# Block compression: which operand of the first layer stays in TensorE's array

## What was changed

The first layer's operands trade places: for each of the 16 slices the 62 columns of blocks are loaded into the array, and the slice's 256 weight columns move through. The result has blocks on 62 partitions and hidden units along the free axis. VectorE copies it to a new tile, hid_tok, and TensorE turns it in two transposes back to hidden units on partitions. One filling chunk now stands between the first layer and the transposes, and one between the transposes and the second layer, for keys and values alike; none stands behind the second layer any more. The number of chunks in this stretch stays at four. The sum for the norm of the compressed keys moves behind the values' first layer and its chunk. ScalarE starts the load of the values' weights once hid_tok of the keys is copied, and VectorE finishes the keys' norm between the values' gelu argument and their tanh.

```diff
--- before.py
+++ after.py
@@ -260,6 +260,7 @@
             pe_in = in_a("pe_in", [P, 2, 16])
             hid = in_a("hid", [P, 2, 64])
             hid2 = in_a("hid2", [P, 2, 64])
+            hid_tok = in_a("hid_tok", [2 * NCMP, CMP_H])
             kcn = in_a("kcn", [P, 2 * NCMP])
             vct = in_a("vct", [NCMP, 2, HD])
             gate_tok = in_a("gate_tok", [P, NT, 24])
@@ -901,11 +902,20 @@
                 pe.wait_ge(*nth("cw1_in", 16 * (v + 1)))
                 pe.wait_ge(*nth("blocks_ready", 2 * v + 2))
                 b = job_bank()
+                for j in range(16):
+                    last = nc.tensor.matmul(b[0:2 * NCMP, 0:CMP_H], cmp_blocks[v][:, j, :, :].rearrange("p g b -> p (g b)"),
+                                            cw1[:, j, :], start=(j == 0), stop=(j == 15))
+                last.then_inc(sem("nsa_job"), 1)
+                fill()
+                if v:
+                    pe.wait_ge(*nth("head_sq", 7))
+                    nc.tensor.matmul(bank[0][:, 0:2 * NCMP], head_ones, sq[:, 0, 0:2 * NCMP], start=True, stop=True)\
+                        .then_inc(sem("head_sum"), 1)
+                pe.wait_ge(*nth("nsa_read", 14 + 3 * v))
+                b = job_bank()
                 for h in range(2):
-                    for j in range(16):
-                        last = nc.tensor.matmul(b[:, h * 64:h * 64 + 2 * NCMP], cw1[:, j, h * P:(h + 1) * P],
-                                                cmp_blocks[v][:, j, :, :], start=(j == 0), stop=(j == 15),
-                                                skip_group_check=True)
+                    last = nc.tensor.transpose(b[:, h * 64:h * 64 + 2 * NCMP], hid_tok[:, h * P:(h + 1) * P],
+                                               ident[0:2 * NCMP, 0:2 * NCMP])
                 last.then_inc(sem("nsa_job"), 1)
                 fill()
                 pe.wait_ge(*nth("gelu", v + 1))
@@ -915,10 +925,6 @@
                         last = nc.tensor.matmul(b[:, 0:2 * NCMP], cw2[:, 0, h, :], hid[:, h, 0:2 * NCMP],
                                                 start=(h == 0), stop=(h == 1))
                     last.then_inc(sem("nsa_job"), 1)
-                    fill()
-                    pe.wait_ge(*nth("head_sq", 7))
-                    nc.tensor.matmul(bank[0][:, 0:2 * NCMP], head_ones, sq[:, 0, 0:2 * NCMP], start=True, stop=True)\
-                        .then_inc(sem("head_sum"), 1)
                 else:
                     for g in range(2):
                         for h in range(2):
@@ -926,8 +932,7 @@
                                                     cw2[:, 1, h, 0:HD], start=(h == 0), stop=(h == 1),
                                                     skip_group_check=True)
                     last.then_inc(sem("nsa_job"), 1)
-            fill()
-            pe.wait_ge(*nth("nsa_read", 17))
+            pe.wait_ge(*nth("nsa_read", 19))
             pe.wait_ge(*nth("kc_normed", 1))
 
             def nsa_scores(n, g, unit, ahead=None):
@@ -1602,17 +1607,16 @@
                     act.dma_start(bias_dram.ap(), rv[:, :]).then_inc(sem("bias_out"), 16)
             head_rms(5)
             fill_out(5)
+            act.wait_ge(*nth("nsa_read", 14))
+            act.dma_start(cw1[:, :, :], cmp_w1[1].rearrange("(j p) n -> p j n", p=P)).then_inc(sem("cw1_in"), 16)
+            fill_out()
             for v in range(2):
                 act.wait_ge(*nth("gelu_arg", v + 1))
                 nc.scalar.activation(hid2[:, :, 0:2 * NCMP], hid2[:, :, 0:2 * NCMP], ACT.Tanh, scale=math.sqrt(2.0 / math.pi))\
                     .then_inc(sem("gelu_tanh"), 1)
                 if v == 0:
 
-                    act.dma_start(cw1[:, :, :], cmp_w1[1].rearrange("(j p) n -> p j n", p=P))\
-                        .then_inc(sem("cw1_in"), 16)
-                    fill_out()
-
-                    act.wait_ge(*nth("nsa_read", 15))
+                    act.wait_ge(*nth("nsa_read", 16))
                     nc.scalar.activation(sq[:, 0, 0:2 * NCMP], kcn[:, :], ACT.Square).then_inc(sem("head_sq"), 1)
                     head_rms(6, 2 * NCMP)
                     fill_out()
@@ -2220,6 +2224,8 @@
             for v in range(2):
 
                 w = 2 * NCMP
+                nc.vector.tensor_copy(hid_tok[:, :], job_bank()[0:w, 0:CMP_H]).then_inc(sem("nsa_read"), 1)
+                mix_shifted(8 if v == 0 else 11)
                 b = job_bank()[:, 0:2 * 64].rearrange("p (h c) -> p h c", h=2)
                 nc.vector.tensor_copy(hid[:, :, 0:w], b[:, :, 0:w]).then_inc(sem("nsa_read"), 1)
                 dve.wait_ge(*nth("nsa_read", job[0]))
@@ -2227,19 +2233,19 @@
                 link(nc.vector.tensor_tensor(t, x, x, ALU.mult))
                 link(nc.vector.scalar_tensor_tensor(t, t, 0.044715, x, ALU.mult, ALU.mult))
                 nc.vector.tensor_tensor(t, t, x, ALU.add).then_inc(sem("gelu_arg"), 1)
-                mix_shifted(8 if v == 0 else 11)
                 if v == 0:
                     mix_shifted(9)
+                else:
+                    dve.wait_ge(*nth("head_rstd", 7))
+                    link(nc.vector.tensor_tensor(kcn[:, :], kcn[:, :], tmp[:, 0, 0:w], ALU.mult))
+                    nc.vector.tensor_scalar(kcn[:, :], kcn[:, :], param("k_norm"), -HD ** -0.5, ALU.mult, ALU.mult)\
+                        .then_inc(sem("kc_normed"), 1)
                 dve.wait_ge(*nth("gelu_tanh", v + 1))
                 link(nc.vector.scalar_tensor_tensor(t, t, 1.0, x, ALU.add, ALU.mult))
                 nc.vector.tensor_scalar(x, t, 0.5, None, ALU.mult).then_inc(sem("gelu"), 1)
                 dve.wait_ge(*nth("gelu", v + 1))
                 if v == 0:
                     nc.vector.tensor_copy(kcn[:, :], job_bank()[:, 0:w]).then_inc(sem("nsa_read"), 1)
-                    dve.wait_ge(*nth("head_rstd", 7))
-                    link(nc.vector.tensor_tensor(kcn[:, :], kcn[:, :], tmp[:, 0, 0:w], ALU.mult))
-                    nc.vector.tensor_scalar(kcn[:, :], kcn[:, :], param("k_norm"), -HD ** -0.5, ALU.mult, ALU.mult)\
-                        .then_inc(sem("kc_normed"), 1)
                     mix_shifted(10)
                 else:
                     nc.vector.tensor_copy(vct[:, :, :].rearrange("n g d -> n (g d)"), job_bank()[0:NCMP, 0:2 * HD])\
```

## The program it belongs to

```python
def compress_blocks(kv, pe, w1, w2):
    b, s, g, dh = kv.shape                       # 1, 512, 2, 64
    chunks = kv.reshape(b, s // CMP_STRIDE, CMP_STRIDE, g, dh)
    n_cmp = s // CMP_STRIDE - CMP_SPAN + 1       # 31 blocks of 32 tokens
    blocks = jnp.concatenate([chunks[:, i:i + n_cmp] for i in range(CMP_SPAN)], axis=2)
    blocks = blocks + pe[None, None, :, None, :]
    flat = blocks.transpose(0, 1, 3, 2, 4).reshape(b, n_cmp, g, CMP_BLOCK * dh)
    return jax.nn.gelu(flat @ w1) @ w2           # 2048 -> 256 -> 64
...
    kc = rmsnorm(compress_blocks(k_c, cmp_pe_k, cmp_w1_k, cmp_w2_k), k_norm_g)
    vc = compress_blocks(v_c, cmp_pe_v, cmp_w1_v, cmp_w2_v)
```

## The kernel as it stood

| what | value |
|---|---|
| median of 3 executions | 1886.91 us (1884.79 to 2291.43) |
| the profiled execution | 1884.94 us |
| its span | 1883.1 us |
| mean granted TensorE clock | 0.993 |
| TensorE busy | 1814.9 us, 96% of the span |
| GpSimd busy | 1261.1 us, 67% |
| VectorE busy | 777.7 us, 41% |
| ScalarE busy | 440.3 us, 23% |
| TensorE's share of the chain that ended last | 91% |

### Profiler output for the unedited kernel

How to read it: one execution, slowest core, us unless ns; L and a number is a source line. 1 busy time by engine, 2 the same in 40 slices (tenths; PEclk the granted TensorE clock), 3 DMA queues, 4 the chain that set the end, 5 groups by cost and what they waited for, 6 DMA issues and landing times.

```text
span 1883.1 us, 29288 instructions
## 1 busy us (share of the span) xinstructions
PE 1814.9 (96%) x11437; PEld 1440.8 (77%) x11437; DVE 777.7 (41%) x1389; ACT 440.3 (23%) x893; POOL 1261.1 (67%) x621
## 2 busy tenths in 40 slices
PE   8999999989899999999999999998879999999998
PEld 6888888866577888888787876666767878888887
DVE  3333351057566333300445344415646355555201
ACT  3000001034522000000322255544424132112000
POOL 6888887855168888878595542233375867777774
PEclk9999999999999999999999999999999999999999
DMA  4222333221022222333342441140024323333331
GB/s 164 99 100 90 105 92 94 94 94 68 12 89 89 101 100 91 93 96 100 126 174 102 156 133 63 46 157 14 4 111 156 100 78 100 97 92 98 93 95 62
DMA packets 59787, 180.32 MB, mean 96 GB/s; under 512 B 7043, under 2 KB 13955, under 8 KB 58796
## 3 DMA queue, kind: packets, MB, share of 16 engines
q1 hardware_dynamic: 50140, 165.83, 26.6%
q10 hardware_dynamic: 9552, 13.13, 2.0%
HBM read 165.81 MB, written 13.13 MB: 95 GB/s over the span
## 4 chain that ended last, share of the span: by engine, by line
PE 91%; DVE 4%; ACT 2%; issue 2%; DMA 0%; SPq 0%; ACTq 0%; DVEq 0%
PE bank L560 25%; PE bank L562 25%; PE bank L561 25%; PE bank L971 1%; PE bank L999 1%; PE bank L944 1%; PE bank L1160 1%; PE bank L649 1%; PE bank L906 1%; PE bank L1132 1%; PE bank L578 1%; PE bank L579 1%; PE bank L582 1%; PE bank L1145 0%; DMA x_tok<-x_dram 0%
## 5 line engine op out<-in xcount | busy, mean ns | idle before, releaser
L468 POOL TENSOR_TENSOR w_hi<-w_raw,one 128x1024 fp32r<-128x1024 f32 (+1 forms) x279 | 526.8, 1888 | 484.8 <-PE bank L562 419.0
L470 POOL TENSOR_TENSOR w_lo<-w_raw,w_hi 128x1024 fp32r<-128x1024 f32 (+1 forms) x279 | 683.2, 2449 | 21.9
L560 PE MATMUL bank<-h_hi,w_hi 128*128 128x512 f32 x1392 | 556.9, 400 | 5.9 <-DVE h_lo L1932 2.3
L562 PE MATMUL bank<-h_hi,w_lo 128*128 128x512 f32 x1392 | 542.5, 390 | 0.0
L561 PE MATMUL bank<-h_lo,w_hi 128*128 128x512 f32 x1392 | 542.5, 390 | 0.0
L560 PEld LDWEIGHTS bank<-h_hi,w_hi 128*128 128x128 f32 x1392 | 261.5, 188 | 71.1 <-issue 11.0
L561 PEld LDWEIGHTS bank<-h_lo,w_hi 128*128 128x128 f32 x1392 | 261.7, 188 | 59.9 <-issue 7.2
L562 PEld LDWEIGHTS bank<-h_hi,w_lo 128*128 128x128 f32 x1392 | 261.6, 188 | 55.1
L560 PE MATMUL bank<-a_hi,w_hi 128*128 128x512 f32 x528 | 205.5, 389 | 0.0
L562 PE MATMUL bank<-a_hi,w_lo 128*128 128x512 f32 x528 | 205.4, 389 | 0.0
L561 PE MATMUL bank<-a_lo,w_hi 128*128 128x512 f32 x528 | 205.4, 389 | 0.0
(11 more groups left out here) (388 smaller groups left out, 2207.3 us busy)
## 6 DMA issues: line engine op xcount, KB each, us to landing
w_raw<-w_ffn_gu_dram SPq DMA_DIRECT2D x88, 512.0 KB, 3.2
w_raw<-w_conv_up_dram SPq DMA_DIRECT2D x44, 512.0 KB, 3.5
w_raw<-w_ffn_down_dram SPq DMA_DIRECT2D x32, 448.0 KB, 3.2
w_raw<-w_ffn_down_dram SPq DMA_DIRECT2D x16, 512.0 KB, 3.5
w_raw<-w_out_dram SPq DMA_DIRECT2D x16, 512.0 KB, 3.5
w_raw<-w_gates_dram SPq DMA_DIRECT2D x16, 512.0 KB, 3.6
w_raw<-w_rwkv_dram SPq DMA_DIRECT2D x14, 512.0 KB, 3.4
w_raw<-w_conv_down_dram SPq DMA_DIRECT2D x16, 448.0 KB, 3.3
```

Of the source, the lines that this page charges most:

```text
L468: nc.gpsimd.tensor_tensor(w_hi[:, s, 0:width], raw, one[:, 0:1].to_broadcast([P, width]), ALU.mult).then_inc(sem("w_rounded"), 1)
L470: nc.gpsimd.tensor_tensor(w_lo[:, s, 0:width], raw, w_hi[:, s, 0:width].bitcast(F32), ALU.subtract).then_inc(sem("w_split"), 1)
L560: nc.tensor.matmul(dst, hi, rhs_hi[:, k, :], start=start and k == k0, stop=False)
L562: last = nc.tensor.matmul(dst, lo, rhs_hi[:, k, :], start=False, stop=stop and k == k1 - 1)
```

## On the chip

The edit cost 0.8% of the run time.

| | before | after |
|---|---|---|
| median time, 6 executions each | 1883.91 us | 1899.28 us |
| lowest to highest | 1880.78 to 2291.43 us | 1896.98 to 1902.71 us |
| profiled execution | 1884.94 us | 1902.71 us |
| its span | 1883.1 us | 1900.8 us |
| mean granted TensorE clock | 0.993 | 0.990 |

The change makes the kernel slower by 0.8%: the ratio of the times is 1.008, with a 95% interval of 1.0069 to 1.0091, or some 15 us; the one execution of 2291.43 us is left out of it.

What follows compares the result with a forecast made beforehand. TensorE was taken to bound the stretch of some 40 us. Swap savings and transposes came out even, and the late table added 6 us to 1886: 1892 us, 0.3% slower, range 1886 to 1897.

Steps and rivals of the forecast that it cites:

- the late table: First scores: distance table's load follows values' tanh with no filling left; masking starts 6.5 us later, TensorE mostly idle; plus 6 us.
- the operand swap is even: First layers: 32 records take about 6.9 us, saving 0.2 to 0.5 us each; transposes with hand-overs, 0.3 us each, cancel it.
- filling chunks keep TensorE fed: Stretch of some 40 us: while VectorE and ScalarE work at the gelu, filling chunks keep TensorE busy, so it bounds the stretch.
- by my count at about 1091.5 us: Values' tanh, which the table's load follows: comes behind layer, chunk, transposes, keys' norm on ScalarE and one shifted mix.

## Review

### Why the prediction was wrong

The prediction said 1892 us, 0.3% slower, in a range of 1886 to 1897. The time was 1899.28 us. The direction was right, the size less than half of what came. Its sum had one term, about 6 us for the late table; the runs showed two more, a second stall of TensorE at the keys' gelu and the slow clock behind both stalls.

Right: the operand swap is even. The prediction worked out 6.9 us for a layer of 32 records of 256 columns from a longer matmul of the kernel before; it took 7.05 us, against 7.09 and 7.36 before. Its reason, that loading the array set the pace, fits the profiles: weight loads were busy for all 7.09 us of the keys' layer before and for 4.24 of 7.05 us after. With the swap, the copy and the transposes put into the kernel before, and all else in the old order, the time was 1885.38 us, a ratio of 0.9992 (0.9976 to 1.0008).

Right in mechanism: the table of distances. It said that the table's load, behind the values' tanh with no filling left, would leave TensorE idle for most of 6.5 us. TensorE idled 6.70 us there, the load took 9.0 us against the 8.4 counted on. Starting that load about ten microseconds earlier in the changed kernel cut the idle to 2.02 us and the time to 1894.44 us, so 4.7 of the 6.70 us were the table's. The moment was wrong: masking began at 1107.45 us and not near 1100.4. The idle came out near the count all the same because the first stall and the slow clock behind it had made TensorE late by about as much, 7 us.

Wrong: that filling chunks keep TensorE fed while VectorE and ScalarE work at the gelu, and with it "by my count at about 1091.5 us" for the values' tanh. It came at 1098.4 us. The count isn't on record step by step, but it fits VectorE operations of the length that they had in the kernel before, 0.29 us. But the new order puts a filling chunk right ahead of the transposes, and GpSimd begins to split the next chunk for about 4.3 us the moment that chunk is used. The keys' gelu now falls into that time, and three of its operations, which have both inputs in SBUF, waited for GpSimd's operations and took 1.50, 2.44 and 2.13 us. TensorE, which was to be covered by the second filling chunk, idled 4.85 us. That is the part of the main cause which the prediction did not have. Giving these operations one input in PSUM (the memory of the banks into which TensorE writes) in place of SBUF, and changing nothing else, made them all 0.29 us, took the idle away, and brought the values' tanh to 1091.93 us, 36.4 us behind the start of the keys' first layer, where the count had 37; the time fell to 1894.76 us. So the count holds without that stall. The kernel before had shown the effect, in the same stretch in a place where it was free: a product of 62 columns of 2.37 us, over together with a GpSimd operation.

Missing: a term for TensorE's clock. Behind both idle stretches the granted clock stood at 0.50, and the work there took 5.6 us more than before (keys' second layer 1.12 against 0.42 us, values' first layer 8.69 against 7.36, first scores 2.4 against 1.7, the chunk behind them 8.48 against 5.67). With the idle at the gelu gone, the values' first layer took 7.12 us and the keys' second layer 0.55, so at that place the slow time came with the idle. The prediction counted an idle stretch at its length alone.

The main cause of the 15 us is thus the order of the work, not the operands: two new stalls of TensorE, 4.85 us at the keys' gelu, which waits for GpSimd, and 6.70 us at the late table, with some 5.6 us of slow clock behind them. With both treated in the changed kernel, the load started behind the values' first layer and the gelu's operations given an input in PSUM, the time was 1889.21 us, 10.1 us less, and in the profiled executions the stretch shrank by 14.0 of the 17.6 us that it had grown by. The profile tells the other 3.6 us nearly all apart: 0.9 us of idle, 0.44 us for the values' copy, 0.5 us of transposes and 1.6 us of slow clock. No run took these away. The medians are 5 us apart, and by their interval of 1.5 to 7.0 us that may be no more than those 3.6.

### What to carry to other kernels

Work that moves on one engine moves against all the others: before counting an operation at its old length, look at what else runs at its new place, above all whether it has two inputs in SBUF on VectorE while GpSimd works. Lengthening a dependent chain by a filler ahead of it does not hide the chain if nothing is left to fill behind its end; look for the transfers that are started by its last step, and start them at the step that really frees their place. Price an idle stretch of TensorE with the slow time behind it: here 11.5 us of idle brought another 5.6.

### What the runs showed of the hardware

VectorE operations with two inputs in SBUF that started while a GpSimd tensor operation ran did not end before it: the five of them in this stretch of the profiles of before and after ended 0.08 to 0.15 us behind it, and an operation of 0.29 us took up to 2.44. Operations with one input in PSUM and one in SBUF took 0.29 us at the same place. The Trainium skill, page SBUF — State Buffer, section Who interferes with whom, states that a VectorE instruction with two SBUF inputs contends with a GpSimd instruction that reads SBUF, and that one with at most one SBUF input outside the two-port modes does not. The traces agree with both halves.

The granted clock also fell behind short breaks, and not each time. With 1.12 us of idle in the first scores the following chunk ran at a clock of 1.00 and took 5.67 us in the kernel before; with the same 1.12 us, and only the operands swapped in that kernel, it ran at 0.80 and took 7.07 us. Behind 2.02 us of idle the scores took 2.42 us at 0.50 with the table's load moved earlier, and 1.70 us at 1.00 with the gelu's input in PSUM as well; the chunk behind them then ran at 0.75 and 0.77. What decides between the two isn't shown by these profiles.
